# A hybrid decoder layer on eight cores: embedding product a tile ahead, gate norms transposed by transfers, last tile's gain on GpSimd

**Trace summary.** One profiled execution on the slowest core, in us unless ns is written; L12 is line 12 of the kernel. 1 busy time (PEld: TensorE's weight loads), 2 busy tenths in 40 slices (PEclk: granted clock), 3 DMA queues, 4 the chain that ended last, 5 costly groups with the idle time before them and its releaser, 6 DMA issues.

```text
span 1839.7 us, 27107 instructions; the slowest of 8 cores (1832.3 to 1839.7 us)
## 1 busy us (share of the span) xinstructions
PE 1781.4 (97%) x10124; PEld 951.4 (52%) x10124; DVE 791.1 (43%) x1241; ACT 512.4 (28%) x925; POOL 137.6 (7%) x136
## 2 busy tenths in 40 slices
PE   5899999999999999999999999999999999999996
PEld 3465545544444566555555555555555555544442
DVE  6565525634533511333323242424241415186976
ACT  4854525745611310000000000000000000026775
POOL 1001222322000000000000000000000000000000
PEclk9899999999999999999999999999999999999998
DMA  9952487055475263434252525252424343291122
GB/s 257 228 127 69 138 190 143 12 104 125 140 141 114 44 114 64 75 57 82 51 88 46 92 47 92 47 91 47 85 54 71 68 73 69 46 183 48 62 74 81
DMA packets 42487, 171.91 MB, mean 93 GB/s; under 512 B 3188, under 2 KB 4596, under 8 KB 38520
## 3 DMA queue, kind: packets, MB, share of 16 engines
q0 software_dynamic: 28960, 108.60, 34.9%
q1 hardware_dynamic: 13112, 61.07, 9.8%
q10 hardware_dynamic: 288, 0.52, 0.1%
HBM read 259.90 MB, written 18.87 MB: 152 GB/s over the span
## 4 chain that ended last, share of the span: by engine, by line
PE 91%; DMA 3%; DVE 2%; issue 2%; ACT 2%; SPq 0%; DVEq 0%; ACTq 0%
PE pf L499 90%; DMA arena<-xp 2%; PE pb L509 2%; DVE arena L471 1%; ACT arena L461 1%; DMA arena<-g_gout 1%; DVE arena L479 0%; DVE arena L748 0%; SPq L191 0%; DVE pf L479 0%; ACT L461 0%; ACT arena L465 0%; ACT L492 0%; ACT arena L492 0%; DVE arena L494 0%
## 5 line engine op out<-in xcount | busy, mean ns | idle before, releaser
L499 PE MATMUL pf<-arena 128*128 128x512 bf16 (+4 forms) x9352 | 1737.7, 350 | 18.3 <-DVE arena L471 4.2
L499 PEld LDWEIGHTS pf<-arena 128*128 128x128 bf16 (+1 forms) x9352 | 901.4, 99 | 834.3 <-issue 35.1
L471 DVE TENSOR_TENSOR arena<-pf,arena 128x512 f32<-128x512 f32 (+3 forms) x677 | 444.7, 661 | 788.1 <-PE pf L499 734.4
L461 ACT ACTIVATE arena<-pf 128x384 bf16<-128x384 f32 (+4 forms) x310 | 160.6, 525 | 978.3 <-PE pf L499 960.0
L461 ACT ACTIVATE arena<-arena 128x512 f32<-128x512 f32 (+8 forms) x122 | 126.7, 1050 | 109.9 <-DVE arena L471 62.4
L479 DVE SCALAR_TENSOR_TENSOR arena<-arena 128x2048 bf16<-128x2048 f32 (+5 forms) x69 | 119.0, 1729 | 10.1 <-DMA arena<-g_gout 4.9
L191 POOL DMA_DIRECT2D arena<-w_f x55 | 39.0, 710 | 999.9 <-PE pf L499 970.8
L471 DVE TENSOR_TENSOR arena<-arena 128x512 f32<-128x512 f32 (+7 forms) x102 | 76.7, 762 | 50.4 <-ACT arena L461 36.2
L475 POOL TENSOR_TENSOR arena<-arena 128x1024 f32<-128x1024 f32 x31 | 72.0, 2331 | 217.7 <-ACT arena L465 126.9
L509 PE MATMUL pb<-arena 128*128 128x128 bf16 x772 | 59.6, 231 | 21.7 <-DVE arena L479 11.2
L465 ACT COPY arena<-pb 128x1024 bf16<-128x1024 bf16 (+1 forms) x54 | 53.7, 1001 | 83.8 <-PE pb L509 83.5
(11 more groups left out here) (35 smaller groups left out, 126.4 us busy)
## 6 DMA issues: line engine op xcount, KB each, us to landing
arena<-w_f POOLq DMA_DIRECT2D x44, 1024.0 KB, 9.3
arena<-w_f POOLq DMA_DIRECT2D x11, 2048.0 KB, 15.6
arena<-xm SPq DMA_DIRECT2D x18, 1024.0 KB, 11.0
arena<-w_tok POOLq DMA_DIRECT2D x8, 2048.0 KB, 23.0
arena<-xp SPq DMA_DIRECT2D x8, 1024.0 KB, 17.8
arena<-st SPq DMA_DIRECT2D x16, 512.0 KB, 4.8
sso<-arena SPq DMA_DIRECT2D x16, 512.0 KB, 3.0
arena<-w_out POOLq DMA_DIRECT2D x4, 2048.0 KB, 27.1
```

Of the source, the lines that this page charges most:

```text
L461: S.op("act", lambda: nc.scalar.activation(out=out, in_=in_, func=func, **kw), reads=reads, writes=writes, cost=c_act(n, ptr) + (0.17 if " ...
L471: S.op("dve", lambda: nc.vector.tensor_tensor(out=out, in0=a, in1=b, op=op), reads=reads, writes=writes, cost=c_dve(n, rate))
L499: ins = nc.tensor.matmul(o, lhsT=l, rhs=r, start=st, stop=sp_)
```

**Timings so far.**

| | before |
|---|---|
| time, median of 3 runs | 1840.01 us (1839.95 to 1840.67) |
| profiled execution | 1841.19 us |
| its span, slowest core (the eight: 1832.3 to 1839.7) | 1839.7 us |
| mean granted TensorE clock of the cores | 0.990 to 0.994 of full speed |
| TensorE matmul busy | 1781.4 us, 97% |
| VectorE, ScalarE, GpSimd busy | 791.1, 512.4, 137.6 us |
| transposes on TensorE, all stages (L509) | 59.6 us x772 |
| from 1820 us to the end, TensorE busy | 1.37 of 20 us |

**Computes.**

```python
h = h + (jax.nn.silu(gate) * up) @ w_ffn_out
# --- per-layer input embedding ---
pe = rmsnorm(p_l @ w_ple, g_ple)                                   # (rows, 256) @ (256, 2048)
h = h + pe * jax.nn.sigmoid(rmsnorm(h, g_ple_gate) @ w_ple_gate)   # (rows, 2048) @ (2048, 2048)
# after the layer
y = rmsnorm(h, g_final)
```

**Change tried.**

- Two of the eight PSUM banks served only the transposes, as bfloat16. All eight are now float32 banks, and the last two are also viewed as bfloat16 for the transposes. The embedding product takes six banks in turn (0 to 3, 6, 7), the gate the other two.
- Embedding products of tiles 4 to 8 are made during the tile ahead, and their scaled result goes to on-chip memory (`zbuf`), in the memory of residual tiles 0 and 1, whose rows are by then stored.
- The normed rows of tiles 2 to 8 are transposed by two transposing transfers each (`dmaT`, 128x1024 bfloat16, issued by SyncE) straight into the operand's place. Tiles 0 and 1 stay with TensorE.
- In the last tile, GpSimd multiplies three of the four blocks by g_final after their square, and the last scaling is a per-row factor, by ScalarE for two blocks and by VectorE for two. The deadlines change with it.

```diff
--- before.py
+++ after.py
@@ -131,6 +131,12 @@
             nb *= s
         prev = self._touch(list(reads) + list(writes)) + [b for b in after]
         self.pend.append(Op("dma", e, (out, in_), list(reads), list(writes), kb, 2.6, prev, nb, boost + self.bst))
+        self.pend[-1].dl = self.dl
+
+    def dmaT(self, out, in_, reads=(), writes=()):
+        nb = 2.0 * in_.shape[0] * in_.shape[1]
+        prev = self._touch(list(reads) + list(writes))
+        self.pend.append(Op("dma", "sp", (out, in_, True), list(reads), list(writes), writes[0], 4.0, prev, nb, self.bst))
         self.pend[-1].dl = self.dl
 
     def _wait(self, e, deps):
@@ -188,7 +194,10 @@
             self.dsems.append(kb)
         self._wait(e, self._deps(o))
         kb.dcnt += 16
-        self.eng[e].dma_start(out=o.fn[0], in_=o.fn[1]).then_inc(kb.dsem, 16)
+        if len(o.fn) == 3:
+            self.eng[e].dma_start(out=o.fn[0], in_=o.fn[1], transpose=True).then_inc(kb.dsem, 16)
+        else:
+            self.eng[e].dma_start(out=o.fn[0], in_=o.fn[1]).then_inc(kb.dsem, 16)
         self._commit((kb.dsem, kb.dcnt), o.reads, o.writes)
 
     def flush(self):
@@ -430,9 +439,11 @@
         MI = Region(arena, 136 * KB, TOTAL)
 
         pf = [es.enter_context(nc.psum_tensor("pf%d" % i, [128, 512], F32)) for i in range(6)]
-        pb = [es.enter_context(nc.psum_tensor("pb%d" % i, [128, 1024], BF16)) for i in range(2)]
-        Bpf = S.bufs(6, "pf")
-        Bpb = S.bufs(2, "pb")
+        for i in range(6, 8):
+            pf.append(es.enter_context(nc.psum_tensor("pf%d" % i, [128, 512], F32)))
+        pb = [pf[i][:].bitcast(BF16) for i in range(6, 8)]
+        Bpf = S.bufs(8, "pf")
+        Bpb = Bpf[6:8]
         rr = {"pf": 0, "pb": 0}
         held = set()
 
@@ -1427,13 +1438,18 @@
             STT(xg[t % 2], h[t], s_[:, 5:6], gpg, ALU.mult, ALU.mult, list(Bh[t]) + [Bs_, Bgpg], [Bxg[t % 2]], D)
 
         def g_norm2(t):
-            norm_p2(xg[t % 2], [Bxg[t % 2]], lambda hf: (catO if hf == 0 else catM)[:, gsl(t), :, :], Bf[gsl(t)], ("act", "dve"))
+            if t < 2:
+                norm_p2(xg[t % 2], [Bxg[t % 2]], lambda hf: (catO if hf == 0 else catM)[:, gsl(t), :, :], Bf[gsl(t)], ("act", "dve"))
+            else:
+                for hf in range(2):
+                    S.dmaT((catO, catM)[hf][:, gsl(t), :, :], xg[t % 2][:, hf * 1024:(hf + 1) * 1024], [Bxg[t % 2]], [Bf[gsl(t)][hf]])
 
         def at(d, f, *a):
             S.dl = d
             f(*a)
             S.dl = None
-        T0, TP = 31.2, 17.2
+        ZT = 4
+        T0, TP = 31.2, 15.8
         for t in range(NT):
             at(3.5 * t, ffn2, [NFB - 1], t, (fss[:, t, :], Bfss[t]))
             if t < 5:
@@ -1461,24 +1477,47 @@
             ACT(sig[i], gb[:], AF.Sigmoid, [Bgb], [Bsig[i]], 512)
             sigs[(t, db)] = i
 
+        PEB = (0, 1, 2, 3, 6, 7)
+        zb, Bzb = {}, {}
+
+        def pebank(t, db):
+            i = PEB[(4 * t + db) % 6]
+            return pf[i][:], Bpf[i]
+
+        def zbuf(t):
+            if t not in zb and t - 2 in zb:
+                zb[t], Bzb[t] = zb[t - 2], Bzb[t - 2]
+            elif t not in zb:
+                RA.l = RA.lo + (t - ZT) * 8 * KB // 4
+                zb[t], r_ = RA.T([128, D], F32)
+                Bzb[t] = S.bufs(4, "z%d_" % t, [part(r_, 2048 * q, 2048) for q in range(4)])
+            return zb[t], Bzb[t]
+
         def pe(t):
             p_, Bp_ = pT[t % 2], BpT[t % 2]
             s_, Bs_ = pst[t % 2], Bpst[t % 2]
             S.dma("pool", p_, pmT[t], writes=[Bp_])
             for db in range(4):
-                pk, Bpk = pf[db], Bpf[db]
-                dense(pk[:], lambda k: p_[:, k, :], lambda k: wple[:, k, db * 512:(db + 1) * 512], 2, [Bp_, Bwple], [Bpk], 512)
-                ACT(junk, pk[:], AF.Square, [Bpk], [Bjunk, Bs_], 512, scale=float(D) ** -0.5, accum_out=s_[:, db:db + 1])
+                pk, Bpk = pebank(t, db)
+                dense(pk, lambda k: p_[:, k, :], lambda k: wple[:, k, db * 512:(db + 1) * 512], 2, [Bp_, Bwple], [Bpk], 512)
+                ACT(junk, pk, AF.Square, [Bpk], [Bjunk, Bs_], 512, scale=float(D) ** -0.5, accum_out=s_[:, db:db + 1])
             S.op("dve", lambda: nc.vector.reduce_sum(out=s_[:, 4:5], in_=s_[:, 0:4], axis=AX.X), reads=[Bs_], writes=[Bs_], cost=0.2)
             RSTD(s_[:, 5:6], s_[:, 4:5], [Bs_], [Bs_])
             for db in range(4):
-                pk, Bpk = pf[db], Bpf[db]
-                STT(pk[:], pk[:], s_[:, 5:6], gpl[:, db * 512:(db + 1) * 512], ALU.mult, ALU.mult, [Bpk, Bs_, Bgpl], [Bpk], 512)
+                pk, Bpk = pebank(t, db)
+                o_, Bo_ = pk, Bpk
+                if t >= ZT:
+                    z_, Bz_ = zbuf(t)
+                    o_, Bo_ = z_[:, db * 512:(db + 1) * 512], Bz_[db]
+                STT(o_, pk, s_[:, 5:6], gpl[:, db * 512:(db + 1) * 512], ALU.mult, ALU.mult, [Bpk, Bs_, Bgpl], [Bo_], 512)
 
         def mix(t, db):
             i = sigs[(t, db)]
-            pk, Bpk = pf[db], Bpf[db]
-            TT(sig[i], pk[:], sig[i], ALU.mult, [Bpk, Bsig[i]], [Bsig[i]], 512)
+            if t < ZT:
+                pk, Bpk = pebank(t, db)
+            else:
+                pk, Bpk = zb[t][:, db * 512:(db + 1) * 512], Bzb[t][db]
+            TT(sig[i], pk, sig[i], ALU.mult, [Bpk, Bsig[i]], [Bsig[i]], 512)
             hs = h[t][:, db * 512:(db + 1) * 512]
             TT(hs, hs, sig[i], ALU.add, [Bsig[i], Bh[t][db]], [Bh[t][db]], 512)
             ACT(sig[i], hs, AF.Square, [Bh[t][db]], [Bsig[i], Bfss[t]], 512, scale=float(D) ** -0.5, accum_out=fss[:, t, db:db + 1])
@@ -1489,12 +1528,27 @@
             RSTD(fss[:, t, 5:6], fss[:, t, 4:5], [Bfss[t]], [Bfss[t]])
 
         def final2(t):
-            w = 1024 if t < 8 else 512
-            for q in range(D // w):
-                hs = h[t][:, q * w:(q + 1) * w]
-                Bhh = Bh[t][q * w // 512:(q + 1) * w // 512]
-                STT(hs, hs, fss[:, t, 5:6], gfin[:, q * w:(q + 1) * w], ALU.mult, ALU.mult, Bhh + [Bfss[t], Bgfin], Bhh, w)
-                S.dma("sp" if q % 2 == 0 or t < 8 else "act", y[t * 128:(t + 1) * 128, q * w:(q + 1) * w], hs, reads=Bhh, key=Bhh[0])
+            for q in range(2):
+                hs = h[t][:, q * 1024:(q + 1) * 1024]
+                Bhh = Bh[t][2 * q:2 * q + 2]
+                STT(hs, hs, fss[:, t, 5:6], gfin[:, q * 1024:(q + 1) * 1024], ALU.mult, ALU.mult, Bhh + [Bfss[t], Bgfin], Bhh, 1024)
+                S.dma("sp", y[t * 128:(t + 1) * 128, q * 1024:(q + 1) * 1024], hs, reads=Bhh, key=Bhh[0])
+
+        def last_gain(db):
+            hs = h[NT - 1][:, db * 512:(db + 1) * 512]
+            PTT(hs, hs, gfin[:, db * 512:(db + 1) * 512], ALU.mult, [Bh[NT - 1][db], Bgfin], [Bh[NT - 1][db]], 512)
+
+        def last_out(db, eng):
+            t = NT - 1
+            hs = h[t][:, db * 512:(db + 1) * 512]
+            B_ = [Bh[t][db]]
+            if eng == "act":
+                ACT(hs, hs, AF.Copy, B_ + [Bfss[t]], B_, 512, 1, scale=fss[:, t, 5:6])
+            elif eng == "dve":
+                TS(hs, hs, fss[:, t, 5:6], None, ALU.mult, None, B_ + [Bfss[t]], B_, 512, 2)
+            else:
+                STT(hs, hs, fss[:, t, 5:6], gfin[:, db * 512:(db + 1) * 512], ALU.mult, ALU.mult, B_ + [Bfss[t], Bgfin], B_, 512)
+            S.dma("act" if eng == "act" else "sp", y[t * 128:(t + 1) * 128, db * 512:(db + 1) * 512], hs, reads=B_, key=B_[0])
 
         def to_sqrt(b):
             S.op("act", lambda: nc.scalar.activation(out=pst[0][:, 4:5], in_=pst[0][:, 4:5], func=AF.Sqrt, bias=EPS, scale=1.0),
@@ -1507,16 +1561,28 @@
             if t == 0:
                 for n_, db in enumerate(order_[1:]):
                     at(b + 3.5 * n_ + 3.5, gate, t, db)
-            at(b + 4.5 if t else b + 12, pe, t)
-            at(b + 9, mix, t, order_[0])
+            last = t == NT - 1
+            if t < ZT:
+                at(b + 1.5 if t else b + 12, pe, t)
+            if t + 1 < NT and t >= ZT:
+                at(b + 9.2, pe, t + 1)
+            at(b + (4.5 if last else 9), mix, t, order_[0])
             for n_, db in enumerate(order_[1:]):
                 if t > 0:
                     at(b + 3.5 * n_ + 3.5, gate, t, db)
-                at(b + 3.5 * n_ + 10, mix, t, db)
-            if t == NT - 1:
+                at(b + 3.5 * n_ + (8 if last else 10), mix, t, db)
+                if last and n_ < 3:
+                    at(b + 3.5 * n_ + 8.1, last_gain, order_[n_])
+            if t == ZT - 1:
+                at(b + 12.2, pe, t + 1)
+            if last:
                 at(b + TP - 1, to_sqrt, Bsig[sigs[(t, order_[3])]])
-            at(b + TP + 5.5 if t < 8 else b + TP + 8, final1, t)
-            at(b + TP + 22 if t < 8 else b + TP + 9, final2, t)
+                at(b + TP + 4, final1, t)
+                for db, eng in zip((order_[3], order_[0], order_[1], order_[2]), ("stt", "act", "dve", "act")):
+                    at(b + TP + 5, last_out, db, eng)
+            else:
+                at(b + TP + 5.5, final1, t)
```

(2 more changed lines are left out.)

**Effect.** New time over old: 0.9942, so faster.

| | before | changed |
|---|---|---|
| ratio to before, 95% interval | | 0.9942 (0.9928 to 0.9956) |
| lowest time | 1839.7 us | 1828.34 us |
| median, without the two runs named below | 1839.95 us | 1828.47 us |
| profiled span, slowest core | 1839.7 us | 1827.2 us |
| last matmul ends | 1821.4 us | 1812.6 us |

By the ratio the change takes 10.7 us (8.1 to 13.2) off 1840. Two of the changed kernel's five runs, 1877 and 1895 us, had the cores of one die at a lower granted clock; the ratio and the median leave them out.

The account below looks back on a forecast made before the run. TensorE was taken to set the pace where the change acts, with a serial VectorE and ScalarE chain behind the last matmul. Savings of 6.3 + 1 + 6.8 = 14 us took 1840 to 1826 us, range 1819 to 1835.

Parts of the forecast that it names:

- Transposes off TensorE, 6.3 us: TensorE, tiles 2 to 8: 14 groups of eight transposes removed, 14 x 0.45 = 6.3 us saved.
- Gaps closed, 1 us: TensorE's gaps, such as one of 0.95 us: products made a tile ahead in more banks close about 1 us.
- The tail, 6.8 us: Serial VectorE and ScalarE chain behind the last matmul: only one block left after it, 12.6 us for 19.4, 6.8 less.
- four writes on two engines 1.5 us: Behind the last matmul: the four gained output writes, 2.74 us before, take 1.5 us on two engines.
- about 4: Behind the last matmul: sigmoid, product, sum and square of the one block left take about 4 us.
- 2: Behind the last matmul: square-root table load and reciprocal take 2 us.
- the 5 us at the end: End of the span: the 5 us from the last scaling to the end stay.
- Slow transfers, the feared case at one in ten: Tiles' transposing transfers need 21.6 us against a 15.5 us period, TensorE waits, about 1862 us; chance about one in ten.

**Why the prediction was right, and where its sum was off.**

The forecast was 1826 us (1819 to 1835) for 1840. The measured ratio of 0.9942 makes it 10.7 us faster, about 1829 us, of which the transfers and the earlier embedding product bring about half each. With the transfers alone in the kernel before (copying, not transposing), the time fell by 4.4 us (2.6 to 6.1); with the product ahead and the new last tile, and every transpose still on TensorE in banks of its own, it fell by 5.0 us (2.9 to 6.8). Together they make 9.4 us; the whole change measured 10.7, with an interval of 8.1 to 13.2. The forecast sum of 14 us was 3.3 too high: the part before the last matmul gave 8.1 us for a forecast 7.3, the part behind it 3.7 for 6.8; that the first was too low hid a little of what the second was too high. Behind the last matmul the gain comes from the last embedding product, which is scaled before that matmul ends: the last reciprocal is there 5.6 us after it, where it was 10.4.

- **Transposes off TensorE, 6.3 us: right, but only in company.** The stretch from the last feed-forward products to the last matmul shrank from 168.0 to 159.9 us: 6.3 for the transposes, 1.3 for waits, 0.5 not accounted for. Alone in the kernel before, the same transfers shortened it by 4.3 us only, since TensorE's waits rose from 3.2 to 5.5 us: it reached the next gate before ScalarE had freed a gate bank. (In that run and in those below that say so the transfers copied instead of transposing; that this costs the same was measured in the changed kernel only.)
- **Gaps closed, 1 us: right in size, half wrong in cause.** Waits fell from 3.2 to 1.9 us. The prediction put that to the product a tile ahead and more banks together. With six banks and (copying) transfers but every product in its own tile the stretch was 159.8 us as well, and with the product ahead in four banks but no transfers 168.1: the tile ahead closes none of it. What is left is the six banks or the new deadlines; no run has one without the other.
- **The tail, 6.8 us: right in mechanism, mis-sized.** It was read as 19.4 us behind a last matmul at 1820.28, the end of TensorE's last row of 139 matmuls. That row came from a view whose window ended at 1820 us and cut it. Read with a window that goes on to the end, the same row has 144 matmuls and 31.24 us (it stands below this item), so the last matmul ended at 1821.37 (the 1.37 us of busy TensorE behind 1820 say the same), the tail was 18.3 us, and the last embedding product's scaling, at 1820.30, began 1.1 us before the last matmul's end and not behind it. After the change the tail is 14.6 us, not 12.6: 3.7 us saved for 6.8, of which the misreading makes 1.1 and the next item the rest.

```profile
1790.12 31.24 PE L499 MATMUL pf<-arena 128*128 128x512 bf16 x144
```

- **The term that failed inside it** is the "four writes on two engines 1.5 us". From the last reciprocal to the end of the last scaling the changed kernel took 3.65 us, since ScalarE issued its first block's store, 1.65 us, before scaling its second. With copying transfers the tail was 14.0 to 14.9 us over the eight cores (median 14.2); with all four stores issued by SyncE besides, the last scaling ended 1.7 us behind the reciprocal and the tail was 12.4 to 12.5 us, on every core. The other terms held: 5.6 us from the last matmul to the reciprocal for "about 4" and "2", and 5.3 for the 5 us at the end.
- **The new last tile, GpSimd's gain and the split scaling, paid nothing as it was built.** With copying transfers, four scalings on VectorE and none of GpSimd's products the tail was 12.9 to 13.0 us on the eight cores, against 14.0 to 14.9 with them. The timed ratios, 0.9925 and 0.9936, don't separate the two kernels; the traces do, by 1.2 us of tail at the medians. With SyncE issuing every store it does pay, 0.5 us (12.5 for 13.0). What pays in the tail is the product ahead: without it the tail was 19.8 us for 14.2 (medians), and the time 4.4 us longer.
- **Slow transfers, the feared case at one in ten: not so.** Fourteen transposing transfers of 128x1024 landed in 3.9 us at the median, against 3.1 for copies of the same bytes, and no wait of TensorE ended with one (one of VectorE's did, 4.3 us). Replaced by copies they left the time the same (0.9936 against 0.9942). The Trainium skill, "VectorE: DVE Perf Modes", section on the three transpose paths, gives 1309 ns for one 128x128 block; eight in 3.9 us, 0.49 us each, show that its figure isn't to be multiplied by the number of blocks.
- **What the prediction missed:** the transfers also make the six banks possible. With the transposes put back on TensorE in the banks that the products now share, the kernel took 1864.7 us, 34 more than changed by the ratios, because transposes waited up to 10.4 us for a mix to free a bank, other matmuls up to 6.1 us for a scaling, and TensorE's granted clock stood at 0.50 when it worked again after either wait. With the products kept to four banks of their own it took about 1835.

**What to carry to other kernels.**

When work leaves the engine that sets the pace, look at what that engine meets next: here a third of 6.3 us came back as waits until banks and order were changed too. Two jobs whose banks are freed by a slow chain shouldn't take turns in the same banks on an in-order queue. In a tail, don't let a compute engine issue a store between two of its own blocks. Before a stretch is measured from the end of a row, check that the view's window doesn't end inside it. And where a single core's trace is read, look at the other seven: the slowest core alone showed 2.4 us for a store that was worth 1.7.

**What the runs showed of the hardware.**

- Long waits cost more than themselves: in the kernel with waits of 10.4 and 6.1 us TensorE's mean granted clock was 0.66 and 0.61 in the 20 us around them, where it was 1.00 in 40 of the 60 us between and 0.96 in the rest. It was granted 0.50 (1.2 of 2.4 GHz) for at least 6 and 11 us once it worked again.
- The issue of a 256 KB store held ScalarE for 0.38 to 3.18 us. In three kernels its issue began 0.25 us after one of SyncE's, with that still in progress: 1.40 to 2.05 us over the eight cores of the changed kernel, 1.35 to 2.09 with copying transfers, 2.19 to 3.18 without the product ahead. In the two kernels with all transposes on TensorE it began 0.04 us before SyncE's: 0.40 us on all sixteen cores. With none of SyncE's in progress (before) it took 0.38. The Trainium skill, "DMA: Bandwidth & Descriptors", section on rules for kernel authors, says that spreading transfers over engines saves only issue time; here, with compute behind the issue, it lost some: 1.7 us of tail, taken back by issuing all four from SyncE. That the overlap with SyncE's issue is what makes it long fits these runs, but was not tried by itself.
- VectorE's 128x1024 float32 scalar-tensor-tensor took 1.28 us alone and 2.29 us where it came behind the start of a GpSimd product of two 128x512 float32 operands. Where VectorE had started first it kept its 1.28 us, and GpSimd's product took 1.57 or 2.12 us, for 1.26 where it was first. That agrees with the Trainium skill, "GPSIMD Engine Reference", section "Specifications", which has the two engines share their way to on-chip memory and contend where VectorE has two operands there.
- A transposing transfer of 256 KB landed in 3.4 to 3.9 us (medians of the eight cores), a copying one in 3.0 to 3.5, and took SyncE's queue mostly 1.2 to 1.6 us to issue for 0.47 to 0.61.
